# Seven gate-and-up tile pairs computed as seven block products each

**Profile.** How to read it: one execution, slowest core, us unless ns; L and a number is a source line. 1 busy time by engine, 2 the same in 40 slices (tenths; PEclk the granted TensorE clock), 3 DMA queues, 4 the chain that set the end, 5 groups by cost and what they waited for, 6 DMA issues and landing times.

```text
span 1004.3 us, 19112 instructions
## 1 busy us (share of the span) xinstructions
PE 986.6 (98%) x7694; PEld 792.5 (79%) x7694; DVE 669.1 (67%) x1046; ACT 400.6 (40%) x761; POOL 471.7 (47%) x495
## 2 busy tenths in 40 slices
PE   6999999999999999999999999999999999999997
PEld 5787777777777777777778888888888888888886
DVE  3799786466566955556547881356665556689987
ACT  4134432321323335445556444542322322345563
POOL 3376557244335766756673447444444444420000
PEclk9999999999999999999999999999999999999999
DMA  9345533122224554213014647343333333345552
GB/s 262 88 130 155 114 95 65 24 66 64 66 66 114 157 152 126 65 33 85 22 58 128 193 127 247 89 147 86 102 93 95 105 88 100 94 125 179 158 164 108
DMA packets 149446, 111.31 MB, mean 111 GB/s; under 512 B 21189, under 2 KB 132047, under 8 KB 149368
## 3 DMA queue, kind: packets, MB, share of 16 engines
q1 hardware_dynamic: 145644, 104.16, 35.8%
q10 hardware_dynamic: 3692, 6.07, 2.2%
q0 software_dynamic: 32, 0.00, 0.0%
HBM read 99.70 MB, written 10.52 MB: 110 GB/s over the span
## 4 chain that ended last, share of the span: by engine, by line
PE 86%; DVE 10%; issue 1%; DMA 1%; POOL 1%; ACT 1%; SPq 0%; DVEq 0%; ACTq 0%
PE ps L2062 33%; PE ps L2010 8%; PE ps L2011 8%; PE ps L2012 8%; PE ps L2076 4%; PE ps L2180 3%; PE ps L2425 3%; PE ps L2543 2%; PE ps L2545 2%; PE ps L2544 2%; PE ps L2367 2%; DVE XF L1295 2%; PE ps L2450 1%; PE ps L2451 1%; PE ps L2449 1%
## 5 line engine op out<-in xcount | busy, mean ns | idle before, releaser
L703 POOL TENSOR_TENSOR WLO<-WRAW,WHI 128x1024 fp32r<-128x1024 f32 (+1 forms) x92 | 204.9, 2228 | 225.7 <-ACT WHI L817 225.6
L2062 PE MATMUL ps<-HLO,WHI 128*128 128x512 f32 x440 | 178.3, 405 | 0.0
L2062 PE MATMUL ps<-HHI,WHI 128*128 128x512 f32 x440 | 175.5, 399 | 1.0 <-DVE HLO L1327 0.7
L817 ACT ACTIVATE WHI<-WRAW 128x1024 fp32r<-128x1024 f32 (+1 forms) x91 | 85.9, 945 | 194.7 <-PE ps L2012 121.4
L2010 PE MATMUL ps<-HHI,WHI 128*128 128x512 f32 x336 | 131.1, 390 | 0.0
L2012 PE MATMUL ps<-HHI,WLO 128*128 128x512 f32 x336 | 130.7, 389 | 0.0
L2011 PE MATMUL ps<-HLO,WHI 128*128 128x512 f32 x336 | 130.7, 389 | 0.0
L2062 PE MATMUL ps<-HHI,WLO 128*128 128x512 f32 x440 | 118.0, 397 | 0.9 <-issue 0.9
L707 POOL CAST WHI<-WRAW 128x256 fp32r<-128x256 f32 (+1 forms) x133 | 62.8, 472 | 106.3 <-PE ps L2062 106.1
L738 POOL TENSOR_TENSOR WLO<-WRAW,WHI 128x256 fp32r<-128x256 f32 x132 | 105.6, 800 | 10.7
L2062 PEld LDWEIGHTS ps<-HHI,WHI 128*128 128x128 f32 x440 | 82.6, 188 | 23.0 <-issue 4.4
(11 more groups left out here) (452 smaller groups left out, 2001.7 us busy)
## 6 DMA issues: line engine op xcount, KB each, us to landing
WRAW<-in_w_in SPq DMA_DIRECT2D x47, 512.0 KB, 4.2
WRAW<-in_w_gate SPq DMA_DIRECT2D x22, 512.0 KB, 3.9
WRAW<-in_w_up SPq DMA_DIRECT2D x22, 512.0 KB, 3.9
WRAW<-in_w_down SPq DMA_DIRECT2D x19, 512.0 KB, 3.8
spilled<-SQ SPq DMA_DIRECT2D x24, 256.0 KB, 2.3
GATES<-spilled SPq DMA_DIRECT2D x6, 768.0 KB, 4.7
WRAW<-in_w_in SPq DMA_DIRECT2D x16, 256.0 KB, 3.7
WRAW<-in_w_branch SPq DMA_DIRECT2D x32, 128.0 KB, 2.9
```

The source lines that it names most:

```text
L703: return pool.tensor_tensor(lo[:, 0:chunks, :], WRAW[:, n % NRAW, 0:chunks, :], hi[:, 0:chunks, :].bitcast(F32), ALU.subtract)
L817: act.activation(split_of(n)[0][:, 0:width_of(n), :], WRAW[:, n % NRAW, 0:width_of(n), :], ACT.Copy).then_inc(w_hi, 1)
L2062: last = pe.matmul(DB[g % 2][:, :], (wlo if which == "low" else whi)[:, c, :], lo if which == "x_low" else hi, start=a == 0, stop=a == 3 * ...
```

**Timings so far.**

- median of 3 runs: 1007.18 us (1006.10 to 1007.76)
- profiled execution: its time / its span: 1006.44 us / 1004.3 us
- TensorE (PE) busy: 986.6 us (98%), 7694 matmuls
- VectorE (DVE) busy: 669.1 us (67%), 1046 instructions
- ScalarE (ACT) busy: 400.6 us (40%)
- GpSimd (POOL) busy: 471.7 us (47%)
- chain that ended last: PE 86%, DVE 10%

**Reference program.**

```python
    h = rms_norm(x, norm_pre_ffn[l])
    f = (jax.nn.silu(h @ ffn_w_gate[l]) * (h @ ffn_w_up[l])) @ ffn_w_down[l]
    x = x + rms_norm(f, norm_post_ffn[l])
```

**Change tried.** In the passes 1 to 7 the second gate-and-up pair (one gate tile and one up tile of the same 128 hidden units) is no longer computed tile by tile. The pair is a 2x2 block matrix: gate and up, by the first and the last four chunks of channels. The tokens are a 2x2 block matrix too: chunks by the two halves of the tokens. Their product is formed from seven block products in place of eight, with sums of the weight blocks (`left_sums`) and of the token blocks (`token_sums`, `token_differences`). Each block product is 12 matmuls of 256 columns. Its results are added on VectorE (`first_sums`, `last_sums`). The low parts of the three operands that are plain blocks are made on GpSimd, those of the four sums on VectorE. The first pair of every pass and the passes 8 to 10 stay plain, but their tiles are split in halves of four chunks; halves and block operands go through a ring of five half-size slots. The loops of SyncE, GpSimd and TensorE over the passes are written out.

The token sums are placed ahead of the `RINV` copy, the block sums of a pass ahead of its first plain gate eviction.

```diff
+SI = list(range(1, 8))
+OPS = ("L11", "S2", "S3", "S1", "L12", "L22", "S4")
...
+POOL_OPS = ("L11", "L12", "L22")
...
# GpSimd
-            with pool.Fori(0, NF // 2 - 1) as i:
-                for u in range(4, 8):
-                    pool.wait_ge(w_hi, i * 4 + (FF0 + u + 1))
-                    lo_part(FF0 + u, 8).then_inc(w_lo, 1)
+            for item in HALVES:
+                m = ITEM[item]
+                hi, lo = item_slot(m)
+                pool.wait_ge(w_hi, FF0 + 4 + m + 1)
+                raw = raw_half(item[1], item[2]) if item[0] == "half" else op_raw(item[1], item[2])
+                pool.tensor_tensor(lo, raw, hi.bitcast(F32), ALU.subtract).then_inc(w_lo, 1)
# ScalarE
+            gate_sigmoid(0, 0)
+            tile_high(FF0 + 4)
+            gate_sigmoid(0, 1)
+            for k in range(4):
+                t_high(k)
+            tile_high(FF0 + 5)
+            for i in range(1, NPAIR):
+                n, last = FF0 + 4 * i, i == NPAIR - 1
+                if i in SI:
+                    op_high(i, "L11")
+                    if i - 1 in SI:
+                        gate_sigmoid(i - 1, 1)
+                    op_high(i, "S2")
+                    op_high(i, "S3")
+                    if i > SI[0]:
+                        gate_sigmoid(i, 0)
+                        hidden_high(i - 1)
+                    op_high(i, "S1")
+                    op_high(i, "L12")
+                    keep_first(i)
+                    op_high(i, "L22")
+                    op_high(i, "S4")
...
+                    tile_high(n + 4)
...
+                    tile_high(n + 5)
+                    continue
...
# VectorE
+            def token_sums():
+                for q, (k, h) in enumerate(((0, 0), (0, 1), (1, 1), (1, 0))):
+                    hi, lo = token_half(k, h)
+                    dve.tensor_tensor(TR[:, q, :, :], hi, lo, ALU.add).then_inc(h2lo_ok, 1)
+            dve.wait_ge(h2lo_ok, 16)
+            token_sums()
             dve.wait_ge(norm_ss, 2)
             dve.tensor_copy(RINV[:, :], R[5][:, :]).then_inc(norm_rinv, 1)
...
+            def left_sums(i):
...
+                dve.tensor_tensor(SW["S1"][:, :, :], l21, l22, ALU.add).then_inc(t_ok, 1)
+                dve.wait_ge(t_ok, t0 + 1)
+                dve.tensor_tensor(l21, l11, l21, ALU.subtract).then_inc(t_ok, 1)
+                dve.tensor_tensor(SW["S2"][:, :, :], SW["S1"][:, :, :], l11, ALU.subtract).then_inc(t_ok, 1)
+                dve.wait_ge(t_ok, t0 + 3)
+                dve.tensor_tensor(SW["S4"][:, :, :], l12, SW["S2"][:, :, :], ALU.subtract).then_inc(t_ok, 1)
+            def op_low(i, o):
...
+                dve.tensor_tensor(lo, op_raw(i, o), hi.bitcast(F32), ALU.subtract).then_inc(x_lo, 1)
+            def first_sums(i):
+                s_ = SI.index(i)
+                add_to(i, "S2", SB[:, i, 1, :], QX, SB[:, i, 1, :], (kept_ok, s_ + 1))
+                hidden_low(i - 1)
...
+                add_to(i, "S3", SB[:, i, 2, :], QZ, SB[:, i, 1, :], (uc_ok, 5 * s_ + 1))
+                op_low(i, "S4")
+                add_to(i, "S1", SB[:, i, 2, :], QV, SB[:, i, 2, :], (uc_ok, 5 * s_ + 2))
+            def last_sums(i):
+                s_ = SI.index(i)
+                dve.wait_ge(item_done, op_done(i, "L12"))
+                dve.tensor_tensor(FTG[:, 1, 0:256], Q11, RINV[:, 0:256], ALU.mult)
+                add_to(i, "L22", SB[:, i, 0, :], QZ, SB[:, i, 1, :], (uc_ok, 5 * s_ + 1))
+                add_to(i, "S4", FTG[:, 1, 256:512], QV, SB[:, i, 1, :], (uc_ok, 5 * s_ + 1))
+                dve.wait_ge(uc_ok, 5 * s_ + 5)
+                dve.tensor_tensor(FTG[:, 1, 256:512], FTG[:, 1, 256:512], RINV[:, 256:512], ALU.mult).then_inc(ff_gate, 1)
+            gate_of(0, 0)
+            gated(0, 0)
+            hidden(0, 0)
+            gate_of(0, 1)
+            token_differences()
+            gated(0, 1)
+            hidden(0, 1)
...
+                if i == SI[0]:
+                    left_sums(i)
+                    token_low(2)
+                    op_low(i, "S2")
+                    token_low(1)
+                    op_low(i, "S3")
+                    token_low(0)
+                    op_low(i, "S1")
+                    token_low(3)
...
+                if i in SI:
+                    left_sums(i)
+                    if i - 1 in SI:
+                        gated(i - 1, 1)
+                        hidden(i - 1, 1)
+                    if i - 1 == SI[0]:
+                        hidden_low(i - 2)
+                    hidden_sums(i - 1)
+                    gate_of(i, 0)
+                    op_low(i, "S2")
+                    gated(i, 0)
+                    op_low(i, "S3")
+                    hidden(i, 0)
+                    op_low(i, "S1")
+                    first_sums(i)
+                    last_sums(i)
+                    continue
# TensorE
-            with pe.Fori(1, NF // 2) as i:
-                for f in range(2):
-                    pe.wait_ge(ff_hid, i * 2 + (f - 1))
-                    ffn_tile(i, f, 0)
-                    ffn_tile(i, f, 1)
+            def ffn_half(n, h, dst):
...
+                pe.wait_ge(w_hi, FF0 + 4 + m + 1)
+                for kk in range(4):
+                    k = 4 * h + kk
+                    pe.matmul(dst, hi[:, kk, :], HHI[:, k, :], start=k == 0, stop=False)
+                    pe.matmul(dst, hi[:, kk, :], HLO[:, k, :], start=False, stop=False)
+                pe.wait_ge(w_lo, half_low(n, h))
+                for kk in range(4):
+                    k = 4 * h + kk
+                    last = pe.matmul(dst, lo[:, kk, :], HHI[:, k, :], start=False, stop=k == 7)
...
+            def seven(i, o):
...
+                if o == "L11":
+                    pe.wait_ge(ff_hid, 2 * i)
+                elif o in ("S2", "S3", "S1"):
+                    pe.wait_ge(h2lo_ok, 24 + ("S2", "S3", "S1").index(o) + 1)
+                elif o == "L12":
+                    pe.wait_ge(kept_ok, s_ + 1)
+                elif o == "L22":
+                    pe.wait_ge(h2lo_ok, 28)
+                    pe.wait_ge(uc_ok, 5 * s_ + 2)
+                elif o == "S4":
+                    pe.wait_ge(uc_ok, 5 * s_ + 3)
+                pe.wait_ge(w_hi, FF0 + 4 + m + 1)
+                for kk in range(4):
+                    pe.matmul(dst, hi[:, kk, :], rhi[:, kk, :], start=opens and kk == 0, stop=False, skip_group_check=True)
+                    pe.matmul(dst, hi[:, kk, :], rlo[:, kk, :], start=False, stop=False, skip_group_check=True)
...
+                for kk in range(4):
+                    last = pe.matmul(dst, lo[:, kk, :], rhi[:, kk, :], start=False, stop=kk == 3, skip_group_check=True)
+                last.then_inc(item_done, 1)
+            for i in range(1, NPAIR):
+                n = FF0 + 4 * i
+                pe.wait_ge(ff_hid, 2 * i - 1)
+                for u in range(2):
+                    for h in range(2):
+                        ffn_half(n + u, h, DB4[u][:, :])
+                if i in SI:
+                    for o in OPS:
+                        seven(i, o)
+                    continue
...
```

More of the change, by code:

```diff
@@ L174, with in_seven, half_low, op_low_of @@
 NV = 3
+SI = list(range(1, 8))
+OPS = ("L11", "S2", "S3", "S1", "L12", "L22", "S4")
+ITEMS = []
+for _i in range(1, NF // 2):
+    for _u in range(2):
+        ITEMS += [("half", FF0 + 4 * _i + _u, _h) for _h in range(2)]
+    if _i in SI:
+        ITEMS += [("op", _i, _o) for _o in OPS]
+    else:
+        ITEMS += [("half", FF0 + 4 * _i + _u, _h) for _u in (2, 3) for _h in range(2)]
+NI = len(ITEMS)
+ITEM = {item: m for m, item in enumerate(ITEMS)}
+LAST_RING = max(m for m, item in enumerate(ITEMS) if item[0] == "op")
+ISLOT = [m % 5 if m <= LAST_RING else 2 * ((item[1] - FF0) % 2) + item[2] for m, item in enumerate(ITEMS)]
+IBEFORE = [max([k for k in range(m) if ISLOT[k] == ISLOT[m]], default=None) for m in range(NI)]
+POOL_OPS = ("L11", "L12", "L22")
+HALVES = [item for item in ITEMS if item[0] == "half" or item[2] in POOL_OPS]
+DVE_OPS = [o for o in OPS if o not in POOL_OPS]
+DNH = FF0 + 4 + NI
+XL0, TK0, UC0, KP0 = len(DVE_OPS) * len(SI), 4 * len(SI), 5 * len(SI), len(SI)
+def in_seven(n):
+    return (n - FF0) // 4 in SI and (n - FF0) % 4 >= 2
+def half_low(n, h):
+    return FF0 + 4 + HALVES.index(("half", n, h)) + 1
+def op_low_of(i, o):
+    return FF0 + 4 + HALVES.index(("op", i, o)) + 1
+def tile_low(n):
+    return n + 1 if n < FF0 + 4 else half_low(n, 1)
+def tile_done(n):
+    return ITEM[("half", n, 1)] + 1
 def is_cmp(n):
@@ L411, in build @@
     VWLO = at("VWLO", 94, [P, NV, T], F32R)
+    TR = at("TR", 16, [P, 4, 4, H2])
+    THI = [at(f"THI{k}", (32, 36, 40, 112)[k], [P, 4, H2], F32R) for k in range(4)]
+    TLO = [at(f"TLO{k}", (76, 80, 84, 116)[k], [P, 4, H2], F32R) for k in range(4)]
+    SW = {"S1": Region(SSUM_AT).take("SW1", [P, 4, P]), "S2": at("SW2", 125, [P, 4, P]), "S4": at("SW4", 127, [P, 4, P])}
+    XS5 = at("XS5HI", 129, [P, 4, P], F32R), at("XS5LO", 131, [P, 4, P], F32R)
```

(215 more changed lines are left out.)

68 lines of the change are left out of this document (35 added, 33 removed).

**Forecast.** TensorE was taken to set the pace in the gate-and-up stage. From 1007.2 us, a 4.1 us gain, 7 us of pass stalls and 4 us at the start gave about 1014 us, range 1003 to 1029 (0.65 slower).

**Outcome.** About level: a run takes 0.32% more time than it did.

| | before | after |
|---|---|---|
| median of 8 runs | 1006.93 us (1006.10 to 1007.76) | 1010.55 us (1008.84 to 1011.52) |
| span of the profiled execution | 1004.3 us | 1007.0 us |
| TensorE, mean granted clock | 1.0 | 0.998 |
| VectorE busy | 669.1 us | 708.0 us |

The ratio is 1.0032, 95% interval 1.0023 to 1.0041: slower by about 3.2 us; the two medians lie 3.6 us apart.

A forecast was written before the change was run, and what follows sets the result against it.

The forecast's parts named there:

- The gain: Gate-and-up stage, TensorE: seven pairs go from 10.67 to 10.08 us each, saving 0.59 us a pair, 4.1 us in all.
- The 256-column term: Block products on TensorE: 84 matmuls of 256 columns at 0.120 us each, 10.08 us a pair.
- The 512-column term: Plain gate-and-up pair on TensorE: 48 matmuls of 512 columns at 0.222 us each, 10.67 us.
- A stall of 1 us in every pass: Gate-and-up passes: VectorE and GpSimd turns make TensorE stall about 1 us a pair, 7 us in all.
- 18.4 us of operations that take turns: Per pass: 9.6 us on VectorE plus 8.8 us of GpSimd halves must take turns within 20.75 us.
- The forecast's way to the other side: GpSimd's shorter halves let VectorE in between, 1 us of the start shows, near 1004 us; chance of faster 0.23.
- The start: First two pairs: token sums ahead of RINV, then differences, high parts and low parts, stall TensorE 4 us.
- The price of one token sum: Start of the stage, VectorE: each of four token sums ahead of the RINV copy takes 1.22 us.

**Why the prediction was right in its direction and wrong in its size.**

**The main cause.** The block products do save time; the one-time preparation of their token operands costs more. With that preparation (on VectorE, and its high parts on ScalarE) cut to 4 columns the kernel took 1002.99 us, 4 us less than before the change (ratio 0.9959); with it, 1010.55 us (1.0032). In the stage it costs 8.4 us (233.03 us against 224.60), where the block products without it save 4.8 us (229.38 us before the change). The larger share, 5.4 us, is that of the four token sums: VectorE began them within 10 ns of the first of the two GpSimd low parts that TensorE needed next, and GpSimd was held up by their length. The other 3 us are the four differences and four low parts on VectorE with the four high parts on ScalarE; with them VectorE was busy for 9.9 of the 10 us from 690 us; with them cut and the sums whole it was busy for 4.8, and TensorE's waits for it in the passes 1 and 2 were gone. What of the 3 us is ScalarE's was not measured apart.

**The gain was forecast as 0.59 us a pair, 4.1 us; it is 0.81 us a pair, and 5.5 us with the plain pairs, which became 0.03 us longer.** The 256-column term held: 84 x 0.120 = 10.08 forecast, 10.07 measured. The 512-column term was taken from a count of matmuls in a 20 us window, 0.222 us each; gate evictions lie 10.88 us apart, which is 0.2267 us for each of 48. An interval between two recurring events is the better ruler.

**A stall of 1 us in every pass, 7 us in all: this step failed.** From pass 3 to pass 7 TensorE waited for nothing; the seven products took 10.07 us each time. The forecast itself had summed 18.4 us of operations that take turns against a pass of 20.75 us, so they fitted, and a stall was put on top without a row for it. The two engines do take turns: the sum of two weight blocks that opens a pass took 1.78 us in the mean, against 0.69 us for the fourth, of the same size. But VectorE had time for it, busy for 16.03 of 20 us, and the turns cost TensorE nothing. The forecast's way to the other side, that GpSimd's shorter halves let VectorE in between, is what the settled passes show; that only 1 us of the start would show did not come true.

**The start was forecast at 4 us; it cost about 9.** The mechanism was named: token sums ahead of RINV while GpSimd works, then differences and low parts into the first two passes. The price of one token sum, 1.22 us, was read from a low part of that size and held, 1.22 us; the size of the stall did not: GpSimd's first low part waited through all four sums (6.84 us for an operation of 2.37 us), and TensorE waited 3.58 us for it. What was not foreseen is that the wait takes the clock along: TensorE idled 3.58 us, started again, and was granted 1.2 GHz in place of 2.4 for about 3 us, 1.6 us of loss; both profiled executions with this wait had it, and the runs in which the wait was gone kept the upper level there. With the four sums whole and the rest of the preparation cut to 4 columns the kernel took 1008.45 us, 5.5 us more than with the sums cut too. The passes 1 and 2 lost 3.6 us more, most of it to VectorE that was still making token operands; 0.7 us of it stayed in pass 2 when the whole preparation was cut, and its cause is open.

**What the turns rest on.** With one wait more, which let the sums begin only behind the two low parts, RINV came 4.85 us later against the small matmuls than with the change, and TensorE's 3.58 us wait was gone all the same: 1008.65 us. So it was GpSimd that was held, and not VectorE's own order. The Trainium skill, page "SBUF — State Buffer", section "Who interferes with whom", says that a VectorE instruction with two SBUF inputs contends with a GpSimd instruction that reads SBUF, for ports that one holds for its whole instruction while the other is blocked, and that the order of issue decides which. The runs agree in kind: sums of 4 columns took up to 2.38 us behind a low part of that length. They differ in who waits and how long: by the trace GpSimd's low part began first, by 10 ns, and yet it waited through four VectorE instructions in a row; the measurement decides.

**Why moving the sums does not mend it.** With the four sums moved behind the hidden units of the first tile pair the wait and the clock's fall went, and yet the kernel took 1008.73 us: of the 5.75 us that these two cost only 2.3 us of the stage stayed won. The work was only moved closer to its readers, and the wait went over to the next tile's high part (1.6 us), which ScalarE makes behind the high parts of the token sums, and to pass 1, whose block products took 12.50 us in place of 11.21. What of the preparation could be done earlier or on another engine wasn't tried.

Net: -4.1 + 7 + 4 = 6.9 us forecast; -5.5 + 0 + 9.1 = 3.6 us by the terms in the trace (3.65 us by the stage's length), and 3.2 us (2.3 to 4.1) by the ratio. That "slower" came out was in part luck: without the stall that did not exist the forecast's other terms cancel, -4.1 + 4, and the start, put 5 us too low, made up for it.

**What to carry to other kernels.**

Price a method's one-time setup apart from its steady gain, and ask in which stage the setup's engine has room: here 0.78 us a pass, seven times, had to pay for some 9 us at the start. When two engines take turns on a memory path, look at who holds the operand that the pacing engine needs next; operations that were in no hurry, started at the same moment, cost 5.4 us here for 4.63 us of work. Where the summed work of an engine fits into a pass, don't add a stall without a row that shows one.

**What the runs showed of the hardware.**

GpSimd and VectorE did not share their time evenly. A GpSimd low part of 2.37 us that began 10 ns ahead of four VectorE sums took 6.84 us, while the four sums took 4.63 us, as long as in the run in which they began behind the low parts; in the run with sums of 4 columns VectorE stood through each of the two low parts, and RINV, which has its input in PSUM, came only behind them, at 667.86, because it stands behind the sums in VectorE's order.

An idle time of 3.58 us on TensorE was followed, 1.2 us after it started again, by about 3 us at a granted clock of 0.50. Waits of up to 1.6 us in the same stage left it at 1.00. That an idle time always does this is not shown: between 10 and 20 us of the execution, where TensorE idles for 1 us or more in every profiled run, the clock fell in two of six.
